# Order of a split piece's matmuls, and what PE waits for ahead of them

## The chip, the cores and the metric

One core of a Trainium2 chip (trn2) runs the whole program. The metric is the device time of one execution in microseconds (us). The engines are named as in the profile: PE (TensorE, matmuls; its weight loads are a row of their own, PEld), DVE (VectorE), ACT (ScalarE), POOL (GpSimd) and SP (SyncE, which here issues the weight transfers). Every engine runs its own stream of instructions in the order in which it was written; the streams meet only at semaphores.

## The reference

Two blocks of a language model on 256 tokens of width 2048, all in float32. Cut to the products that carry the time:

```python
def first_block(x, ...):
    u = x @ w_in                       # 2048 x 10544: RWKV-7, mLSTM and gate columns
    y_r = rwkv7(u_r); y_m = mlstm(u_m) # recurrences over the 256 tokens, 1024 wide each
    mix = (sigmoid(g_r) * (y_r @ w_br) + sigmoid(g_m) * (y_m @ w_bm)) @ w_out
    x = layer_norm(ALPHA * x + mix)
    moe = hier_moe(x, w_rg, w_re, w_gate, w_up, w_down)  # 32 experts, top 2, width 512
    ple = sigmoid(x @ w_pg) * (p @ w_ple)
    return layer_norm(ALPHA * x + moe + ple)

def even_layer(x):                     # chunked attention beside an S5 recurrence
    q, k, v, u, z_a, z_b = split(rmsnorm(x) @ w_in_even)
    return x + concat(attention(q, k, v) * silu(z_a), s5(u, z_b)) @ w_out_even

def odd_layer(x):                      # attention with forget gates, 16 heads of 128
    q, k, v, z, f = split(rmsnorm(x) @ w_in_odd)
    return x + (forgetting_attention(q, k, v, f) * silu(z)) @ w_out_odd
```

After the odd layer comes one more rmsnorm. The result must agree with float32, so a product of two rounded operands is not enough; this is why the kernel below splits operands.

## The kernel before, in words

**Split pieces.** A weight matrix is used in pieces of 256 rows (two k-tiles of 128) by 512 columns, 512 KB each; the first product of the program has one of 288 columns. Of most matrices a piece is split: the high half `hi` is the weight rounded to the engine's fast format fp32r, the low half `lo` is what is left, weight minus `hi`. The tokens `x` (and each later left-hand side: the mixers' outputs, the normed `x1`, the odd layer's `o`) are transposed and split in the same manner into `xh` and `xl`. A product is then three matmuls into one PSUM sum: `xh*hi`, `xh*lo`, `xl*hi`. Split are the first block's `w_in`, `w_br`, `w_bm`, `w_out`, `w_pg`, the even layer's `w_out_even`, and all of the odd layer. Not split are the experts' weights and the even layer's products in (plain f32 there).

**How a piece travels.** SP loads piece j into one of six raw buffers (`sync_program`, line 3245). ACT copies raw to `hi` (event `"hi", j`), DVE subtracts to `lo` (event `"halved", j`); there are three pairs of halves. ACT and DVE wait until PE has made event `"used"` of the piece three before, and SP waits for `"halved"` of the piece six before. In `split_to` (line 208) ACT and DVE do these steps at places written into their programs (`more`, `past`, `ahead_of`: usually two pieces ahead of the result that they work on next), among all their other work: adding up and evicting PSUM, the recurrences' elementwise work, softmax, norms. Both queues are in order.

**How PE takes a piece.** `piece` (line 147) gives the next piece and makes PE wait for its `"halved"`, so for both halves at once. `pieces_a` (line 634) has tokens as the stationary operand and 512 columns moving: 2 blocks of 128 tokens x 2 k-tiles x 3 products = 12 matmuls. `pieces_b` (line 666) has the weights stationary, 128 columns at a time, and the 256 tokens moving: 4 x 2 x 3 = 24 matmuls. In both, the three products of one (block, k-tile) stand one behind the other. `rows_of` (line 721) is the same for a narrow matrix held whole. `wait_ge` (line 49) leaves out a wait whose semaphore value the engine has waited for before. Both piece functions are generators; `some(work, n)` issues the next n pieces of one, so that PE's program is an order written out by hand in which pieces fill the time of other work. The program is built several times, so that what a later line makes known (the order of the pieces, event counts) can be used on an earlier one.

**Waits for tokens.** `start=` lists give `pieces_a` an order of k-tiles for its first column block and the event to wait for ahead of each: `mi.o` (output product of the mixers, `("mi.lo", k // 2)`), `ev.out` and `od.out` (output products of the even and odd layers, `("ev.oT", u)` and `("od.oT", k // 2)`). In the stages "in" (first product, `ur6`) and "moe" (`pl.g0`, after the layer norm) PE turns 512 columns of x with eight transposes (`turn_columns`), waits for the split of an earlier quarter (`in.xTc`, `l1.Tc`: the low half) and then issues pieces on it. DVE makes the low halves with `in.xTc` and so on after the high ones, `in.xTh`, `l1.Th`, `mi.hi` and `od.oTh`.

**Stages in order.** "in" and rwkv, mlstm, mix, then moe (layer norm, `w_pg`, routing, and from some 1015 us to 1940 us of the span 32 experts, whose weights SP loads in 1 MB quarters into ten buffers), even (attention and S5), odd (to the end: `od.q`, `od.k`, `od.v`, then `od.z` between the heads' softmax, then `od.out`).

Of the kernel before, what the change touches and what calls it, by code (L numbers as in the profile page):

```python
# [107 lines left out]
class Tensor(Engine):  # L108
# [38 lines left out]
    def piece(self, name, e, r0, kt, c0, n, rows=128, halved="dve"):  # L147

        w = self.stream
        j = len(w.made)  # L150
        spec = (name, e, r0, kt, c0, n, rows, halved)
        w.made.append(spec)
        if w.known and w.known[j] != spec:
            raise ValueError("the order of the pieces changed")
        self.wait_ge(("halved" if halved else "landed", w.tag, j))
        return j, *w.views(j, spec)


# [189 lines left out]
def build(nc, I, out, plan=None, last=False):  # L348
    with ExitStack() as ctx:
# [141 lines left out]
        x1T = xT  # L491
# [118 lines left out]
        def tensor_program(e):  # L610
# [23 lines left out]
            def pieces_a(p, key, xt, KT, wn, c0, ncols, *after, bias=None, ex=None, of=(0, 1, 2, 3), halves="dve",  # L634
                         start=()):


                split = isinstance(xt, list)
                for ci, c in enumerate(range(0, ncols, 512)):
                    n = min(512, ncols - c)  # L640
                    v = half(p.take(key, ci, of=of))[:, :, 0:n]
                    p.wait_ge(*after)
                    if bias is not None:
                        for b in range(2):
                            p.mm(v[:, b, :], ones[0:1, 0:128], bias[0:1, c:c + n], True, False)
                    steps = start if start and ci == 0 else [(g0, ()) for g0 in range(0, KT, 2)]
                    for i, (g0, ready) in enumerate(steps):
                        p.wait_ge(*ready)
                        j, hi, lo_ = p.piece(wn, ex, 128 * g0, 2, c0 + c, n, halved=split and halves)
                        for b in range(2):  # L650
                            tb = slice(128 * b, 128 * b + 128)
                            for k in range(2):
                                st, sp = bias is None and i + k == 0, i == KT // 2 - 1 and k == 1
                                done = ("used", p.stream.tag, j) if b == 1 and k == 1 else None
                                if split:
                                    xh, xl = [z[g0 + k][:, tb] if isinstance(z, list) else z[:, g0 + k, tb] for z in xt]
                                    p.mm(v[:, b, :], xh, hi[:, k, :], st, False)
                                    p.mm(v[:, b, :], xh, lo_[:, k, :], False, False)
                                    p.mm(v[:, b, :], xl, hi[:, k, :], False, sp, event=done)
                                else:  # L660
                                    p.mm(v[:, b, :], xt[:, g0 + k, tb], hi[:, k, :], st, sp, event=done)
                        if i == KT // 2 - 1:
                            p.names((key, ci))
                        yield

            def pieces_b(key, xt, KT, wn, c0, ncols, *after, first=0, of=(0, 1, 2, 3), halves="dve"):

                split = isinstance(xt, list)
                for ci in range(first, first + ncols // 512):
                    c = c0 + 512 * ci  # L670
                    v = pe.take(key, ci, of=of).rearrange("p (m t) -> p m t", m=4)
                    pe.wait_ge(*after)
                    for g0 in range(0, KT, 2):
                        j, hi, lo_ = pe.piece(wn, None, 128 * g0, 2, c, 512, halved=split and halves)
                        for m in range(4):
                            cm = slice(128 * m, 128 * m + 128)
                            for k in range(2):
                                st, sp = g0 + k == 0 and m % 2 == 0, g0 + k == KT - 1
                                done = ("used", "s", j) if m == 3 and k == 1 else None
                                if split:  # L680
                                    xh, xl = xt[0][:, g0 + k, :], xt[1][:, g0 + k, :]
                                    pe.mm(v[:, m, :], hi[:, k, cm], xh, st, False)
                                    pe.mm(v[:, m, :], hi[:, k, cm], xl, False, False)
                                    pe.mm(v[:, m, :], lo_[:, k, cm], xh, False, sp, event=done)
                                else:
                                    pe.mm(v[:, m, :], hi[:, k, cm], xt[:, g0 + k, :], st, sp, event=done)
                        if g0 == KT - 2:
                            pe.names((key, ci))
                        yield
# [31 lines left out]
            def rows_of(key, wn, xt, n, halves, *after, of=(0, 1, 2, 3)):  # L721
# [5 lines left out]
                for k in range(16):  # L727
                    pe.mm(o, hi[:, k, :], xt[0][:, k, :], k == 0, False)
                    pe.mm(o, hi[:, k, :], xt[1][:, k, :], False, False)
                    pe.mm(o, lo_[:, k, :], xt[0][:, k, :], False, k == 15, event=("used", "s", j) if k == 15 else None)  # L730
                pe.names((key,))

# [474 lines left out]
            def even():  # L1207
# [82 lines left out]
                def scores(u):  # L1290
                    pp = (pe.take("ev.s", u, 0, of=(2, 3)), pe.take("ev.s", u, 1, of=(2, 3)))
                    pe.wait_ge(("ev.q.c", 1), ("ev.k.c", 1))
                    for i in range(2):
                        for part in range(2):
                            for j in (2 * i, 2 * i + 1):
# [4 lines left out]
                                      True, True, event=("ev.s", u, 1) if j == 3 and part else None)  # L1300

                out = pieces_a(pe, "ev.out", oTr, 16, "w_out_even_2", 0, 2048, of=(0, 1),
                               start=[(2 * k, (("ev.oT", u),)) for k, u in
                                      ((0, 0), (1, 1), (2, 2), (4, 4), (5, 4), (6, 5), (7, 5), (3, 3))])
                scores(0)
                some(rest, 1)
# [28 lines left out]
            def odd():  # L1335
# [32 lines left out]
                def scores(u):  # L1368
                    for g2 in range(2):
                        ps = pe.take("od.s", u, g2, of=(2, 3))  # L1370
                        pe.wait_ge(("od.q.c", 3), ("od.k.c", 3))
                        for j in range(2):
# [5 lines left out]

                gates = pieces_b("od.z", hT_, 16, "w_in_odd_2", 6144, 2048, of=(0, 1))
                out = pieces_a(pe, "od.out", oTk, 16, "w_out_odd_2", 0, 2048, of=(0, 1),  # L1380
                               start=[(2 * k, (("od.oT", k // 2),)) for k in range(8)])
                scores(0)
                some(gates, 2)
                for u in range(4):
# [16 lines left out]
                some(out, 30)  # L1401

            pe.stage("in")
            first = pieces_a(pe, "ur6", xT, 16, "w_in", 3072, 288)
            for j, part in enumerate(((0,), (0, 1), (1, 2), (2, 3, 3))):
                turn_columns("in.xT", x, j, (f"landed.in{j}",), ("ident",))
                for i in part:
                    pe.wait_ge(("in.xTc", i))
                    some(first, 1)
            rwkv_inputs()  # L1410
            pe.stage("rwkv")
            rwkv()
# [9 lines left out]
            proj_b("mi.gm", xT, 16, "w_in", 8496, 2048)  # L1422
            proj_b("mi.bm", ymT, 8, "w_bm", 0, 2048, ("ml.Tc", 1))
            outs = pieces_a(pe, "mi.o", xT, 16, "w_out", 0, 2048, of=(0, 1),
                            start=[(2 * k, (("mi.lo", k // 2),)) for k in range(8)])
            some(outs, 16)
            v = pe.take("pl.T", of=(2,)).rearrange("p (k b t) -> p k b t", k=4, b=2)
            pe.wait_ge(("landed.p",))
# [4 lines left out]
            pe.stage("moe")  # L1433
            for c in range(2):
                proj_a(pe, f"pl.e{c}", pT, 2, "w_ple", 512 * c, 512, ("pl.Tc",), of=(2 + c,))
            gates = pieces_a(pe, "pl.g0", x1T, 16, "w_pg", 0, 512, of=(0, 1))
            other = (0, 1)
            for j, part in enumerate(((0,), (0, 1), (1, 2), (2, 3, 3))):
                turn_columns("l1.T", x, j, ("l1.x", j), of=other)
                if j:  # L1440
                    other = (ring.made["l1.T", j][1],)
                for i in part:
                    pe.wait_ge(("l1.Tc", i))
                    some(gates, 1)
            logits_of(other)
            first_of = (ring.made["pl.g0", 0][1],)
            for c in range(1, 4):
# [1956 lines left out]
```

## Time and profile before

| what | before |
|---|---|
| time of three runs | 3013.43, 3017.59, 3017.84 us; median 3017.59 |
| profiled execution, own time | 3016.59 us |
| its span | 3014.8 us |
| mean granted clock of PE | 0.992 |
| PE busy, matmuls | 2872.3 us, 95% of the span |
| PE weight loads (PEld) | 2044.7 us, 68% |
| DVE, ACT, POOL busy | 1525.3 us (51%), 874.0 us (29%), 273.1 us (9%) |
| moved by DMA | 729.94 MB, mean 242 GB/s |

Busy shares are of the whole span, over stages that have different limits; the stages' own shares stand in the page's second part, which cuts the span into 40 slices:

```profile
PE   8999998999999999999999999889999999999998
PEld 6778778999976633333333333258858889998986
DVE  5675555674657422222222222257887465544655
ACT  4532224444434311120111100020002445344553
```

A digit is a slice's busy share in tenths. The weight loads of PE overlap its matmuls, so PEld's time is not added to PE's. A matmul's end in the trace is modelled and can lie later than the start of the next one. "L137" and "L292" are lines of helpers that record every matmul and every tensor_tensor of the program; what a row is for is told by its tiles' shapes and its place in time. An entry such as `[2.12 <-DVE t L292]` on a timeline row says that the engine was idle for 2.12 us ahead of it, and that a DVE operation of line 292 ended the idle time.

### The profile page before, as it was taken

The numbers are of one execution on the slowest core, as the hardware profiler recorded it, in microseconds if no ns is written. First come the engines' busy times: TensorE is split into PE (matmuls) and PEld (weight loads), VectorE is DVE, ScalarE is ACT, GpSimd is POOL, SyncE is SP. The second block draws the span as 40 slices with busy tenths as digits, with TensorE's granted clock in tenths as the row PEclk, the third lists the DMA queues.
The fourth block names the chain that finished last, engine by engine and source line by source line (L and its number), as shares of the span: only waits on it lengthen the run. The fifth ranks groups of instructions, "written<-read, shape, count | busy, mean of one in ns | idle before, by whom it ended". The sixth has DMA issues, their size and how long they took to land.

```text
span 3014.8 us, 42375 instructions
## 1 busy us (share of the span) xinstructions
PE 2872.3 (95%) x18068; PEld 2044.7 (68%) x18068; DVE 1525.3 (51%) x1820; ACT 874.0 (29%) x1075; POOL 273.1 (9%) x252
## 2 busy tenths in 40 slices
PE   8999998999999999999999999889999999999998
PEld 6778778999976633333333333258858889998986
DVE  5675555674657422222222222257887465544655
ACT  4532224444434311120111100020002445344553
POOL 2001111000100000000000000046552000100100
PEclk9999999999999999999999999999999999999999
DMA  7652332356575699999999999954454467888643
GB/s 247 195 163 89 103 95 85 120 175 189 186 234 182 245 421 425 425 425 425 425 425 425 425 425 425 424 195 146 138 154 149 140 176 149 209 190 184 155 157 139
DMA packets 218940, 729.94 MB, mean 242 GB/s; under 512 B 16803, under 2 KB 19425, under 8 KB 168695
## 3 DMA queue, kind: packets, MB, share of 16 engines
q1 hardware_dynamic: 212647, 703.75, 66.7%
q0 software_dynamic: 5008, 21.30, 2.1%
q8 instruction: 144, 2.36, 0.3%
q10 hardware_dynamic: 1088, 2.10, 0.2%
q14 instruction: 53, 0.43, 0.0%
HBM read 721.54 MB, written 2.11 MB: 240 GB/s over the span
## 4 chain that ended last, share of the span: by engine, by line
PE 69%; DVE 13%; DMA 13%; ACT 3%; issue 1%; POOL 0%; DVEq 0%; SPq 0%; ACTq 0%
PE psum L137 68%; DMA t<-in_w_up 12%; DVE t L292 10%; ACT t L263 2%; PE psum L143 2%; DVE t L303 1%; DMA t<-in_w_out 1%; DMA t<-t 0%; ACT t L258 0%; DVE t L307 0%; ACT t L265 0%; DVE t L315 0%; DVE t L311 0%; ACT L263 0%; DVE t L297 0%
## 5 line engine op out<-in xcount | busy, mean ns | idle before, releaser
L137 PE MATMUL psum<-t,t 128*128 128x256 f32 (+10 forms) x17006 | 2787.3, 376 | 94.8 <-DVE t L292 69.3
L137 PEld LDWEIGHTS psum<-t,t 128*128 128x128 f32 (+6 forms) x17006 | 1961.3, 172 | 879.4 <-issue 557.4
L292 DVE TENSOR_TENSOR t<-t,t 128x1024 fp32r<-128x1024 f32 (+6 forms) x681 | 822.5, 1208 | 479.3 <-ACT t L263 421.4
L263 ACT ACTIVATE t<-t 128x1024 fp32r<-128x1024 f32 (+7 forms) x517 | 519.8, 1005 | 748.2 <-PE psum L137 534.1
L292 DVE TENSOR_TENSOR t<-t,psum 128x1024 f32<-128x1024 f32 (+3 forms) x258 | 238.3, 924 | 728.0 <-PE psum L137 446.8
L263 ACT ACTIVATE t<-psum 128x1024 f32<-128x1024 f32 (+5 forms) x265 | 199.6, 753 | 1314.2 <-PE psum L137 1240.5
L337 POOL TENSOR_TENSOR t<-t,t 128x1024 f32<-128x1024 f32 (+8 forms) x125 | 210.7, 1685 | 546.3 <-DVE t L292 396.4
L292 DVE TENSOR_TENSOR t<-psum,t 128x1024 f32<-128x1024 f32 (+6 forms) x123 | 108.5, 882 | 117.6 <-PE psum L137 91.2
L143 PE MATMUL psum<-t,t 128*128 128x128 f32 (+1 forms) x550 | 83.9, 288 | 27.3 <-ACT t L265 8.4
L143 PEld LDWEIGHTS psum<-t,t 128*128 128x128 f32 (+1 forms) x550 | 63.2, 145 | 66.5 <-issue 37.7
L83 POOL DMA_DIRECT2D t<-in_s_bre x1 | 0.6, 563 | 957.6 <-DVE t L315 957.6
L278 DVE COPY t<-psum 128x256 f32<-128x256 f32 (+4 forms) x74 | 38.0, 513 | 53.2 <-PE psum L137 35.3
L311 DVE TENSOR_TENSOR_SCAN t<-t,t 128x256 f32<-128x256 f32 (+1 forms) x65 | 44.7, 688 | 2.2
L263 ACT ACT_TABLE_LOAD x34 | 43.6, 1283 | 4.7 <-issue 1.6
L265 ACT ACTIVATE t<-psum,t 128x256 f32<-128x256 f32 (+1 forms) x72 | 33.9, 470 | 32.7 <-PE psum L137 15.9
L299 DVE TENSOR_SCALAR t<-t,t,t 128x64 f32<-128x64 f32 x128 | 40.2, 314 | 4.6
L137 PE MATMUL psum<-t 64*64 64x64 f32 (+2 forms) x512 | 32.5, 255 | 6.6 <-ACT t L263 5.8
L258 ACT ACTIVATE t<-t,t 128x128 f32<-128x128 f32 (+1 forms) x64 | 29.1, 455 | 25.2 <-DVE t L297 22.9
L137 PEld LDWEIGHTS psum<-t 64*64 64x64 f32 (+2 forms) x512 | 26.6, 161 | 9.8 <-ACT t L263 7.5
L307 DVE TENSOR_REDUCE t<-t 128x4 f32<-128x256 f32 (+9 forms) x42 | 32.3, 769 | 1.5
L303 DVE SCALAR_TENSOR_TENSOR t<-t,t,t 128x512 f32<-128x512 f32 (+3 forms) x48 | 29.6, 618 | 1.9
L83 POOL DMA_DIRECT2D f_rows<-t x1 | 0.6, 565 | 317.9 <-DVE t L311 317.9
(71 smaller groups left out, 287.4 us busy)
## 6 DMA issues: line engine op xcount, KB each, us to landing
t<-in_w_gate SPq DMA_DIRECT2D x128, 1024.0 KB, 16.7
t<-in_w_up SPq DMA_DIRECT2D x128, 1024.0 KB, 18.4
t<-in_w_down SPq DMA_DIRECT2D x128, 1024.0 KB, 17.1
t<-in_w_in SPq DMA_DIRECT2D x160, 512.0 KB, 3.5
t<-in_w_in_odd SPq DMA_DIRECT2D x128, 512.0 KB, 5.5
t<-in_w_in_even SPq DMA_DIRECT2D x96, 512.0 KB, 3.8
t<-in_w_out SPq DMA_DIRECT2D x32, 512.0 KB, 5.3
t<-in_w_pg SPq DMA_DIRECT2D x32, 512.0 KB, 4.3
```

What stands on the lines that cost most here:

```text
L137: ins = self.e.matmul(o, l, r, start=start, stop=stop, skip_group_check=True)
L143: ins = self.e.transpose(o, i, self.ident[0:k, 0:k])
L258: self.put(self.e.activation(o, i, ACT.Exp, bias=bias, scale=1.0, accum_out=sums), event)
L263: self.put(self.e.activation(o, i, f, scale=scale), event)
L265: self.put(self.e.activation(o, i, f, bias=bias, scale=scale), event)
L278: self.put(self.e.tensor_copy(o, i), event)
L292: self.put(self.e.tensor_tensor(o, a, b, op), event)
L299: self.put(self.e.tensor_scalar(o, a, s1, s2, o1, o2), event)
L303: self.put(self.e.scalar_tensor_tensor(out=o, in0=a, scalar=s, in1=b, op0=o1, op1=o2), event)
L307: self.put(self.e.tensor_reduce(o, i, AX.X, op), event)
L311: self.put(self.e.tensor_tensor_scan(o, d0, d1, init, o0, o1), event)
L337: self.put(self.e.tensor_tensor(o, a, b, op), event)
```

## The change

A piece is awaited by its high half alone. Inside a piece all products with `hi` come first, then a wait for the low half, then the products with `lo`. Where tokens have just been split (lists with a third entry), the product with the tokens' high half comes first after a wait for that half, then `xh*lo`, and `xl*hi` last, after a wait for the tokens' low half. The number of matmuls and the tiles are the same, and so are the programs of ACT, DVE, POOL and SP. The event `"used"` of a piece stays on its last matmul.

```diff
-        self.wait_ge(("halved" if halved else "landed", w.tag, j))
+        self.wait_ge(("hi" if halved else "landed", w.tag, j))
...
-                    steps = start if start and ci == 0 else [(g0, ()) for g0 in range(0, KT, 2)]
-                    for i, (g0, ready) in enumerate(steps):
+                    steps = start if start and ci == 0 else [(g0, (), ()) for g0 in range(0, KT, 2)]
+                    for i, (g0, ready, low) in enumerate(steps):
                         p.wait_ge(*ready)
                         j, hi, lo_ = p.piece(wn, ex, 128 * g0, 2, c0 + c, n, halved=split and halves)
-                        for b in range(2):
+                        parts = [(b, k) for b in range(2) for k in range(2)]
+
+                        def tokens(z, b, k):
                             tb = slice(128 * b, 128 * b + 128)
-                            for k in range(2):
+                            return z[g0 + k][:, tb] if isinstance(z, list) else z[:, g0 + k, tb]
+
+                        if not split:
+                            for b, k in parts:
                                 st, sp = bias is None and i + k == 0, i == KT // 2 - 1 and k == 1
-                                done = ("used", p.stream.tag, j) if b == 1 and k == 1 else None
-                                if split:
-                                    xh, xl = [z[g0 + k][:, tb] if isinstance(z, list) else z[:, g0 + k, tb] for z in xt]
-                                    p.mm(v[:, b, :], xh, hi[:, k, :], st, False)
-                                    p.mm(v[:, b, :], xh, lo_[:, k, :], False, False)
-                                    p.mm(v[:, b, :], xl, hi[:, k, :], False, sp, event=done)
-                                else:
-                                    p.mm(v[:, b, :], xt[:, g0 + k, tb], hi[:, k, :], st, sp, event=done)
+                                p.mm(v[:, b, :], tokens(xt, b, k), hi[:, k, :], st, sp,
+                                     event=("used", p.stream.tag, j) if b == 1 and k == 1 else None)
+                        else:
+                            for b, k in parts:
+                                p.mm(v[:, b, :], tokens(xt[0], b, k), hi[:, k, :], bias is None and i + k == 0, False)
+                                if not low:
+                                    p.mm(v[:, b, :], tokens(xt[1], b, k), hi[:, k, :], False, False)
+                            p.wait_ge(("halved", p.stream.tag, j))
+                            for b, k in parts:
+                                p.mm(v[:, b, :], tokens(xt[0], b, k), lo_[:, k, :], False,
+                                     not low and i == KT // 2 - 1 and k == 1,
+                                     event=("used", p.stream.tag, j) if not low and b == 1 and k == 1 else None)
+                            p.wait_ge(*low)
+                            for b, k in parts if low else ():
+                                p.mm(v[:, b, :], tokens(xt[1], b, k), hi[:, k, :], False,
+                                     i == KT // 2 - 1 and k == 1,
+                                     event=("used", p.stream.tag, j) if b == 1 and k == 1 else None)
...
-                        for m in range(4):
-                            cm = slice(128 * m, 128 * m + 128)
-                            for k in range(2):
-                                st, sp = g0 + k == 0 and m % 2 == 0, g0 + k == KT - 1
-                                done = ("used", "s", j) if m == 3 and k == 1 else None
-                                if split:
-                                    xh, xl = xt[0][:, g0 + k, :], xt[1][:, g0 + k, :]
-                                    pe.mm(v[:, m, :], hi[:, k, cm], xh, st, False)
-                                    pe.mm(v[:, m, :], hi[:, k, cm], xl, False, False)
-                                    pe.mm(v[:, m, :], lo_[:, k, cm], xh, False, sp, event=done)
-                                else:
-                                    pe.mm(v[:, m, :], hi[:, k, cm], xt[:, g0 + k, :], st, sp, event=done)
+                        parts = [(m, slice(128 * m, 128 * m + 128), k) for m in range(4) for k in range(2)]
+                        for m, cm, k in parts:
+                            st, sp = g0 + k == 0 and m % 2 == 0, g0 + k == KT - 1
+                            if split:
+                                pe.mm(v[:, m, :], hi[:, k, cm], xt[0][:, g0 + k, :], st, False)
+                                pe.mm(v[:, m, :], hi[:, k, cm], xt[1][:, g0 + k, :], False, False)
+                            else:
+                                pe.mm(v[:, m, :], hi[:, k, cm], xt[:, g0 + k, :], st, sp,
+                                      event=("used", "s", j) if m == 3 and k == 1 else None)
+                        if split:
+                            pe.wait_ge(("halved", "s", j))
+                            for m, cm, k in parts:
+                                pe.mm(v[:, m, :], lo_[:, k, cm], xt[0][:, g0 + k, :], False, g0 + k == KT - 1,
+                                      event=("used", "s", j) if m == 3 and k == 1 else None)
...
                     pe.mm(o, hi[:, k, :], xt[0][:, k, :], k == 0, False)
                     pe.mm(o, hi[:, k, :], xt[1][:, k, :], False, False)
+                pe.wait_ge(("halved", "s", j))
+                for k in range(16):
                     pe.mm(o, lo_[:, k, :], xt[0][:, k, :], False, k == 15, event=("used", "s", j) if k == 15 else None)
...
-                               start=[(2 * k, (("ev.oT", u),)) for k, u in
+                               start=[(2 * k, (("ev.oT", u),), ()) for k, u in
                                       ((0, 0), (1, 1), (2, 2), (4, 4), (5, 4), (6, 5), (7, 5), (3, 3))])
...
                 out = pieces_a(pe, "od.out", oTk, 16, "w_out_odd_2", 0, 2048, of=(0, 1),
-                               start=[(2 * k, (("od.oT", k // 2),)) for k in range(8)])
+                               start=[(2 * k, (("od.oTh", k // 2),), (("od.oT", k // 2),)) for k in range(8)])
...
-            first = pieces_a(pe, "ur6", xT, 16, "w_in", 3072, 288)
+            first = pieces_a(pe, "ur6", xT, 16, "w_in", 3072, 288,
+                             start=[(2 * k, (("in.xTh", k // 2),), (("in.xTc", k // 2),)) for k in range(8)])
             for j, part in enumerate(((0,), (0, 1), (1, 2), (2, 3, 3))):
                 turn_columns("in.xT", x, j, (f"landed.in{j}",), ("ident",))
-                for i in part:
-                    pe.wait_ge(("in.xTc", i))
-                    some(first, 1)
+                some(first, len(part))
...
             outs = pieces_a(pe, "mi.o", xT, 16, "w_out", 0, 2048, of=(0, 1),
-                            start=[(2 * k, (("mi.lo", k // 2),)) for k in range(8)])
+                            start=[(2 * k, (("mi.hi", k // 2),), (("mi.lo", k // 2),)) for k in range(8)])
...
-            gates = pieces_a(pe, "pl.g0", x1T, 16, "w_pg", 0, 512, of=(0, 1))
+            gates = pieces_a(pe, "pl.g0", x1T, 16, "w_pg", 0, 512, of=(0, 1),
+                             start=[(2 * k, (("l1.Th", k // 2),), (("l1.Tc", k // 2),)) for k in range(8)])
             other = (0, 1)
             for j, part in enumerate(((0,), (0, 1), (1, 2), (2, 3, 3))):
                 turn_columns("l1.T", x, j, ("l1.x", j), of=other)
                 if j:
                     other = (ring.made["l1.T", j][1],)
-                for i in part:
-                    pe.wait_ge(("l1.Tc", i))
-                    some(gates, 1)
+                some(gates, len(part))
```

In `pieces_a` a list of `(g0, ready, low)` stands where one of `(g0, ready)` stood; `parts` is the list of (block, k-tile) pairs of a piece.

## Rows read from the trace of the kernel before

**Rows 1.** The page's parts 1 (busy time) and 4 (the chain, by engine).

```profile
PE 2872.3 (95%) x18068; PEld 2044.7 (68%) x18068; DVE 1525.3 (51%) x1820; ACT 874.0 (29%) x1075; POOL 273.1 (9%) x252
...
PE 69%; DVE 13%; DMA 13%; ACT 3%; issue 1%; POOL 0%; DVEq 0%; SPq 0%; ACTq 0%
```

**Rows 2.** Who PE waited for, whole span: total us, times, longest us.

```profile
PE psum L137 <- DVE t L292: 69.3, 122, 3.3
```

**Rows 3.** Stretches, MoE stage: length, busy by engine (PE first), clock, DMA share, GB/s.

```profile
1015.00:1940.00 925.00, 877.31 (x4177) 340.63 (x4177) 249.12 (x428) 106.72 (x138) 2.18 (x4) 1.00 1.00 417
```

**Rows 4.** Groups by form: ACT whole span, PE and PEld 2600 to 2612.

```profile
L263 ACT ACTIVATE t<-t 128x1024 fp32r<-128x1024 f32 x462 | 493.6, 1068 | 602.0 <-PE psum L137 524.6 <-DVE t L292 42.8 <-DMA t<-in_w_out 9.0
...
L137 PE MATMUL psum<-t,t 128*128 128x256 f32 x103 | 12.4, 282 | 0.0
...
L137 PEld LDWEIGHTS psum<-t,t 128*128 128x128 f32 x103 | 12.3, 188 | 0.0
```

**Rows 5.** Timeline, 126 to 132: start, us, engine, operation, [idle before <-its end].

```profile
127.22 3.40 ACT L263 ACTIVATE t<-t 128x1024 fp32r<-128x1024 f32 x3
...
128.31 3.85 DVE L292 TENSOR_TENSOR t<-t,t 128x1024 fp32r<-128x1024 f32 x3 [2.27 <-ACT t L263]
...
129.59 2.59 PE L137 MATMUL psum<-t,t 128*128 128x512 f32 x10 [1.45 <-DVE t L292]
```

**Rows 6.** Timeline, PE alone, 490 to 990: stalls ahead of split pieces.

```profile
529.22 13.17 PE L137 MATMUL psum<-t,t 128*128 128x256 f32 x96 [2.46 <-DVE t L292]
...
577.96 4.65 PE L137 MATMUL psum<-t,t 128*128 128x256 f32 x24 [2.84 <-DVE t L292]
...
630.70 5.96 PE L137 MATMUL psum<-t,t 128*128 128x256 f32 x48 [2.57 <-DVE t L292]
...
637.08 3.11 PE L137 MATMUL psum<-t,t 128*128 128x256 f32 x24 [0.41 <-DVE t L292]
...
782.05 11.66 PE L137 MATMUL psum<-t,t 128*128 128x256 f32 x96 [0.56 <-DVE t L292]
...
845.23 5.15 PE L137 MATMUL psum<-t,t 128*128 128x512 f32 x21 [1.15 <-DVE t L292]
...
916.35 4.41 PE L137 MATMUL psum<-t,t 128*128 128x512 f32 x12 [2.37 <-DVE t L292]
...
973.79 9.30 PE L137 MATMUL psum<-t,t 128*128 128x512 f32 x32 [0.92 <-DVE t L292]
...
983.72 6.56 PE L137 MATMUL psum<-t,t 128*128 128x512 f32 x27 [0.63 <-DVE t L292]
```

**Rows 7.** Timeline, 2790 to 2900: PE's stalls, and the copies from 2839.50.

```profile
2808.90 4.37 PE L137 MATMUL psum<-t,t 128*128 128x256 f32 x24 [2.12 <-DVE t L292]
...
2839.50 2.24 ACT L263 ACTIVATE t<-t 128x1024 fp32r<-128x1024 f32 x2
...
2842.27 0.89 PEld L137 LDWEIGHTS psum<-t,t 128*128 128x128 f32 x7 [0.24 <-DVE t L292]
...
2888.93 11.35 PE L137 MATMUL psum<-t,t 128*128 128x256 f32 x81 [2.11 <-DVE t L292]
```

**Rows 8.** Busy time by stretch, behind the stall at 2808.90.

```profile
2811.70:2813.20 1.50, 1.50 (x9) 1.50 (x8) 1.23 (x2) 1.31 (x3) 1.42 (x2) 0.50 0.18 68
```

**Rows 9.** Timeline, first stage, 4 to 31.

```profile
8.10 1.23 DVE L292 TENSOR_TENSOR t<-psum,t 128x1024 fp32r<-128x1024 f32 x1 [6.64 <-ACT t L263]
...
9.43 1.62 DVE L292 TENSOR_TENSOR t<-t,t 128x576 fp32r<-128x576 f32 x2
...
10.34 3.22 PE L137 MATMUL psum<-t,t 128*128 128x288 f32 x12 [3.33 <-DVE t L292]
...
16.20 1.23 DVE L292 TENSOR_TENSOR t<-psum,t 128x1024 fp32r<-128x1024 f32 x1 [4.21 <-ACT t L263]
...
17.48 1.87 PE L137 MATMUL psum<-t,t 128*128 128x288 f32 x12 [0.78 <-DVE t L292]
```

**Rows 10.** Chain that ended last, 28 to 46: start, us, what.

```profile
34.30 7.18 DMA t<-t
```

## The prediction, made before the change was run

> **What bounds the kernel now.** I read the page's first and fourth parts, then who TensorE (PE) waits for, then the stages, then PE's stalls one at a time beside ACT and DVE. PE is busy for 95% of the span, and the chain that ended last lies on it for 69%, with 13% on DVE and 13% on DMAs [rows 1]. So what PE does not do costs time, and the largest cause of that is DVE's line 292, the line of all its tensor_tensor operations, the subtraction that makes the weights' low half among them: 122 waits, 69.3 us [rows 2]. The MoE stage is another matter: there the DMAs are busy without a pause at 417 GB/s and PE waits for weights [rows 3]. It has no split pieces in its expert loop, so the change can't shorten it, but it can begin earlier. Everything after it is PE again.
>
> How a piece reaches PE: ACT copies the raw weights to the high half (one of 462 copies, 1068 ns each [rows 4]), DVE subtracts (1.23 us in the stalls below), PE starts about 0.05 us after the subtraction. Where PE was early, its wait is in three kinds, and they are worth different amounts.
>
> **What is removed, added and moved.** No matmul is added or removed; each product is only issued in another place of its piece. Two orders could differ in pace, so I looked at an undisturbed stretch: 103 matmuls of 256 columns in 12.4 us, 120 ns each [rows 4], across all three products and four piece borders, each border with a wait. Pace by product or by border is not visible, so reordering costs 0 there, and the second wait per piece, when its semaphore is already up, also costs 0. Bounds: if each of some 460 new waits showed one weight load of 188 ns [rows 4], it would be +86 us; if all PE stalls listed below vanished outright, -40 us. I take 0 for the wait, because the rows show exactly such a wait inside the 120 ns pace.
>
> The Trainium skill, "Advanced Engine Details and Errata", section "Miscellaneous Facts", gives 50-100 ns for a sequencer to read a semaphore; as an estimate, 460 of those are 23 to 46 us, and by that page this change would end between about 3017 and 3040 us. The trace disagrees for a wait that is already fulfilled, since the four borders in [rows 4] leave no such 50 ns.
>
> What replaces a stall: PE starts when the high half is there, works 2/3 of the piece (16 of 24 matmuls at 120 ns, 1.92 us; for 512 columns 8 of 12 at 5.15/21 = 0.245 us [rows 6], about as long) and then needs the low half. Hence the gain at a stall is its start minus the later of "PE free" and "high half ready", unless the low half is more than 1.9 us late; beyond that the piece still ends 1.9 us earlier. The profile's idle is smaller than the loss, since a matmul's modelled length is 282 ns against the pace of 120 [rows 4]: add 0.16 us per stall.
>
> **Kind 1: copy and subtraction both late.** ACT was held by other work, so the subtraction follows the copy at once and PE waits for both. At 129.59 the copy starts at 127.22, the subtraction at 128.31 [rows 5]; PE could start at 128.33: gain 1.26. The same pattern stands at 529.22, 577.96, 630.70, 845.23 and 973.79 [rows 6]. Where an engine that does not wait for PE sets the copy's time, earlier gains are lost there and only 1.26 remains. So four smaller stalls between 498 and 520 count for nothing (ACT's exponentials before 529.22 don't wait for PE), and 529.22 itself is cut to 0.8 by the next DVE result that PE needs at 543. 845.23 follows a weight load that lands late behind a burst of other loads, so the gain of the stall at 818 is swallowed and 1.26 stands for both. 973.79 and its twin 983.72 share one 1.26, because DVE's own chain leads to the second. 637.08 [rows 6] adds 0.6 to 630.70. Sum: 1.26 + 0.8 + 1.26 + 1.86 + 1.26 + 1.26 = 7.7 us.
>
> **Kind 2: only the subtraction late.** DVE was at other work while the high half lay ready. At 782.05 PE is idle for 0.56 [rows 6], 0.72 with the correction; three of these (also at 794.27 and 806.49) make 2.2. At 299.30 a stall of about 1 us gives only 0.2, as PE's next step there waits for a DVE result that queues behind two more subtractions. The stretch 2790-2900 is richest: 2808.90, a run of small stalls up to 2842.27, the same run again 32 us later, and 2888.93 [rows 7]. At 2808.90 PE can start 2.3 earlier and the low half is 0.4 beyond its 1.92, and after the stall the granted clock is 0.50 [rows 8], 1.2 GHz, which made this piece 4.37 us long [rows 7] where 24 such matmuls otherwise take 3.11 [rows 6]; with 0.4 us of standing I expect it to stay at full. The next piece then waits for its own copy, so I count 2.66. The run of small stalls merges into one limit, the copy behind ACT's softmax work: the first of the two copies from 2839.50 ends at 2840.56, so the piece that starts at 2842.27 [rows 7] could start at 2840.61: 1.66, twice. At 2888.93 it is 1.92 + 1.4 of clock = 3.3. Sum of the stretch 2.66 + 3.32 + 3.3 = 9.3, of which 2.2 is clock.
>
> **Kind 3: tokens' low part.** In the first stage the first piece waits for token copy, token subtraction (8.10-9.33) and the weights' subtraction (9.43 on), and starts at 10.34 [rows 9]. Now 4 of its 12 matmuls go before both: 1.0. Three times (17.48 is the first) PE waits until the tokens' subtraction (16.20 for 1.23) has ended [rows 9]; now the 8 matmuls with the high tokens fill that: 0.78 + 0.16 each, 2.8. What is late next: at 43.68 a subtraction stands behind DVE's wait for a transfer of 7.18 us [rows 10], which moves earlier only if the busy DMAs let it; if not at all, the 1.9 of above survives, say 2.0; if wholly, 3.8 and the stall of about 0.5 there, 4.3. I take 3.5. At 916.35 [rows 6] the same change of tokens saves 1.2, and the steps after it, DVE's own, come 1.2 earlier with it. The two other lists that now name the high part wait for data that is early anyway (no stall beside them): 0.
>
> **Sum.** Before the MoE stage 7.7 + 2.2 + 0.2 + 3.5 + 1.2 = 14.8; the MoE stage is as long as before but starts 14.8 earlier; 1940-2790 has no stall of this sort; the last stretch 9.3; the tail after the last matmul 0. Together 24.1 us. The profiled execution took 3016.59 us (span 3014.8), 1.0 below the median of 3017.59, so 3016.6 - 24.1 = 2992.5, and against the median **2993.5 us**.
>
> On other queues: the transfer queue waits for the end of the subtraction before it reuses a raw buffer, ACT and DVE wait for the end of a piece before they reuse a half; neither event moves later. Behind the new wait on PE stand only the rest of its own piece and what stood behind that piece anyway. While PE runs the first 2/3, nothing that it holds back could have started before.
>
> **Rivals.**
> (a) The earlier start is lost in the MoE stage. For it: DMA share 1.00 there [rows 3]; if the loads, not PE, fixed when that stage ends, the 14.8 go. Against it: the loads of that stage follow PE's releases of buffers before it, and the DMAs are not full before about 1000. Time: 3017.6 - 9.3 = 3008.
> (b) ACT and DVE take back more than I saw: their queues are in order and half of the stalls end on work that doesn't wait for PE. Half of 24: 3005.
> (c) Slower. The mid-piece wait stops the weight loads from running ahead, in every split piece. Price 188 ns [rows 4] times 460 = 86 us: 3017.6 - 24 + 86 = 3080. It decides from 24.1 / 460 = 52 ns per piece. Against it stands the pace in [rows 4]. The Trainium skill, "TensorE: Matmul & The Clock Gate", section "Part 2: What happens when you issue a matmul", says that loads are pulled ahead of running matmuls; it does not say that a fulfilled wait ends this, and nothing here shows that it does.
> (d) It does nothing: PE merely stands in the middle of a piece instead of before it. That needs low halves over 1.9 us later than the high ones at most stalls; in the rows it is 1.2. About 3016.
> (e) More: the clock also stays up at other stalls (577.96 is followed by a slow piece of 4.65 us [rows 6]) and the cuts I made don't apply: 35 us, 2982.
>
> **How the numbers follow.** Chances: forecast 0.69, (a) 0.07, (b) 0.12, (c) 0.03, (d) 0.03, (e) 0.06. The forecast's own range is 2987 to 3000: the first stage's 2.0 to 4.3, the clock's 2.2, and a few us for kind 1. Taking in most of (a), (b) and (e), 2984 to 3007 holds about 8 in 10 with something to spare. What a measurement of this kernel can tell from no change is about 0.2%, 6 us: faster by more than that 0.93 (forecast, (b), (e), nearly all of (a)), within it 0.04, slower 0.03.
>
> **What would show it.** Right: in the changed profile PE's wait for line 292 falls from 69.3 to about 45; 129.59's stall is about 1.2 shorter; the three stalls of 782-806 are gone; the undisturbed stretch still runs at 120 ns; the piece after 2808 is no longer 4.37 us; the MoE stage begins about 15 us earlier and lasts as long. Wrong: a gap in the middle of pieces whose halves were long ready (c), PE's start of the MoE stage earlier but its end not (a), or waits of the old length for line 292 a few matmuls later (b, d).

## The result: 2991.5 us, 0.84% faster

The changed kernel takes 2991.5 us (median of four runs, 2988.44 to 2995.02) against 3017.49 us before; ratio 0.9916, 95% interval [0.9903, 0.9928]. Forecast were 2993.5 us. Five more runs of it on another occasion have a median of 2992.72 us. The first profiled execution is the longest of its four: 2995.02 us, span 2993.3 us.

The page's parts 1 and 4 of the kernel after, against [rows 1], and whom PE waited for in it (total us, times, longest us), against [rows 2]:

```profile
PE 2867.2 (96%) x18068; PEld 2042.5 (68%) x18068; DVE 1525.9 (51%) x1820; ACT 874.4 (29%) x1075; POOL 276.4 (9%) x252
...
PE 72%; DMA 12%; DVE 12%; ACT 3%; issue 1%; SPq 0%; DVEq 0%; POOL 0%; ACTq 0%
```

```profile
PE psum L137 <- DVE t L292: 39.7, 95, 2.6
PE psum L137 <- ACT t L263: 25.5, 36, 2.0
```

Before, the second of these lines was:

```profile
PE psum L137 <- ACT t L263: 15.2, 26, 1.2
```

Work is the same, instruction for instruction; the wait for DVE fell from 69.3 to 39.7 us, while that for ACT, whose copy now comes last at many stalls, rose from 15.2 to 25.5; together they fell by 19.3 us. DVE runs the same 1820 operations in the same order in all these kernels (but for two subtractions that e6 and e7 put earlier, ahead of 50 us), so the n-th of one trace can be held against the n-th of another. This is when it ends compared with the trace before (us, minus is earlier), at eleven such operations; "again" is the second profile of the changed kernel, e1 to e7 are the experiments below; the first column is the time in the trace before. The last two rows are the time that PE was granted half clock (1.2 GHz; the rest is 2.4), summed over the records:

| at | after | after, again | e5 | e1 | e2 | e4 | e7 |
|---|---|---|---|---|---|---|---|
| 32 | -3.6 | -4.0 | -3.4 | 0.0 | 0.3 | -3.7 | -3.0 |
| 61 | 0.0 | -0.8 | -1.7 | 0.6 | 0.4 | -2.0 | -3.8 |
| 560 | 0.6 | -1.9 | -5.8 | 0.4 | 1.7 | -4.2 | -5.7 |
| 650 | -3.3 | -5.7 | -9.5 | 2.5 | 1.8 | -7.6 | -12.8 |
| 769 | -4.1 | -6.5 | -10.3 | 2.5 | 1.8 | -7.6 | -13.7 |
| 859 | -8.4 | -11.1 | -13.5 | 2.3 | 1.1 | -11.6 | -17.7 |
| 1008 | -11.1 | -13.3 | -15.6 | 2.7 | 1.4 | -13.9 | -20.1 |
| 1946 | -10.9 | -13.5 | -15.7 | 2.6 | 1.3 | -13.5 | -20.1 |
| 2784 | -11.2 | -13.8 | -15.9 | 3.2 | 1.2 | -14.2 | -20.6 |
| 2862 | -15.9 | -18.7 | -20.9 | 2.2 | -3.6 | -17.8 | -25.8 |
| 2923 | -21.5 | -24.1 | -26.2 | 2.2 | -9.1 | -21.7 | -31.4 |
| half clock, 14 to 1000 (before: 23.9) | 27.3 | 27.3 | 20.5 | 30.7 | 27.3 | 17.1 | 20.5 |
| half clock, 2050 to 2970 (before: 6.8) | 0 | 0 | 0 | 3.4 | 0 | 0 | 0 |

Two things are to be seen. The gain arises where it was forecast: in steps before 1008, none from there to 2784, and then 10.2 us in 140. And the executions of one kernel differ by some 2 us before 1008; the odd stage does not (10.24, 10.30 and 10.32 from 2784 to 2923 in the columns after, again and e5).

Stretches of the trace after (length, busy by engine with PE first, clock, DMA share, GB/s): the MoE stage, eleven us earlier than in [rows 3], and a stretch of the first stage:

```profile
1004.00:1929.00 925.00, 876.98 (x4177) 340.58 (x4177) 249.01 (x428) 106.85 (x138) 2.18 (x4) 1.00 1.00 417
45.20:48.40 3.20, 3.20 (x9) 2.42 (x9) 2.90 (x4) 1.06 (x1) 0.00 (x0) 0.50 0.83 238
```

PE's timeline after (start, us, engine, operation, idle before and what ended it). The stalls of [rows 4 to 7] answer to these lines:

```profile
127.98 3.77 PE L137 MATMUL psum<-t,t 128*128 128x512 f32 x15 [0.33 <-ACT t L263]
...
527.64 3.10 PE L137 MATMUL psum<-t,t 128*128 128x256 f32 x24 [2.02 <-ACT t L263]
...
577.30 3.12 PE L137 MATMUL psum<-t,t 128*128 128x256 f32 x24 [1.58 <-ACT t L263]
...
627.27 17.98 PE L137 MATMUL psum<-t,t 128*128 128x256 f32 x149 [1.32 <-ACT t L263]
...
775.83 36.34 PE L137 MATMUL psum<-t,t 128*128 128x256 f32 x279
...
906.79 3.02 PE L137 MATMUL psum<-t,t 128*128 128x512 f32 x12 [1.21 <-ACT t L263]
...
972.71 11.63 PE L137 MATMUL psum<-t,t 128*128 128x512 f32 x52 [0.62 <-ACT t L263]
...
2805.78 6.59 PE L137 MATMUL psum<-t,t 128*128 128x256 f32 x41 [0.36 <-DVE t L292]
...
2870.82 9.39 PE L137 MATMUL psum<-t,t 128*128 128x256 f32 x77 [0.20 <-DVE t L292]
```

Where both copy and subtraction were late, PE now waits for ACT, and about 1.25 us less: 2.84 became 1.58 (577.96, now 577.30). The same holds where tokens were late (916.35, now 906.79: 2.37 became 1.21). Where only DVE was late the stall is gone: 279 matmuls run through from 775.83 to 812, where three stalls stood. The stalls that were 2.12 and 2.11 at 2808.90 and 2888.93 are 0.36 and 0.20, in the middle of a piece.

### The profile page after: what moved, and what is told of

It is laid out like the page before. It is cut to its first block, busy times and chain, and to the rows that moved or that the text cites. A ratio compares the mean times of both kernels' runs of the same rounds, so it can differ in the third digit from the quotient of the medians.

```text
span 2993.3 us, 42351 instructions
## 1 busy us (share of the span) xinstructions
PE 2867.2 (96%) x18068; PEld 2042.5 (68%) x18068; DVE 1525.9 (51%) x1820; ACT 874.4 (29%) x1075; POOL 276.4 (9%) x252
## 3 DMA queue, kind: packets, MB, share of 16 engines
HBM read 721.54 MB, written 2.11 MB: 242 GB/s over the span
## 4 chain that ended last, share of the span: by engine, by line
PE 72%; DMA 12%; DVE 12%; ACT 3%; issue 1%; SPq 0%; DVEq 0%; POOL 0%; ACTq 0%
PE psum L137 70%; DMA t<-in_w_up 10%; DVE t L292 9%; ACT t L263 2%; PE psum L143 2%; DVE t L303 1%; DMA t<-in_w_out 1%; ACT t L265 1%; DMA t<-t 1%; DVE t L311 0%; DVE t L307 0%; DMA t<-in_w_in 0%; ACT L263 0%; DVE t L315 0%; DVE t L299 0%
## 5 line engine op out<-in xcount | busy, mean ns | idle before, releaser
L137 PE MATMUL psum<-t,t 128*128 128x256 f32 (+10 forms) x17006 | 2781.1, 376 | 75.6 <-DVE t L292 39.7
L265 ACT ACTIVATE t<-psum,t 128x256 f32<-128x256 f32 (+1 forms) x72 | 33.9, 471 | 33.9 <-PE psum L137 15.9
L137 PEld LDWEIGHTS psum<-t 64*64 64x64 f32 (+2 forms) x512 | 27.2, 165 | 11.1 <-ACT t L263 7.5
## 6 DMA issues: line engine op xcount, KB each, us to landing
t<-in_w_down SPq DMA_DIRECT2D x128, 1024.0 KB, 17.1
```

The lines of the kernel that those rows point to most:

```text
L137: ins = self.e.matmul(o, l, r, start=start, stop=stop, skip_group_check=True)
L265: self.put(self.e.activation(o, i, f, bias=bias, scale=scale), event)
```

## The experiments

**e1: the order alone.** The changed kernel's order of products, the waits of before.

```diff
-        self.wait_ge(("hi" if halved else "landed", w.tag, j))
+        self.wait_ge(("halved" if halved else "landed", w.tag, j))
...
-    start=[(2 * k, (("od.oTh", k // 2),), (("od.oT", k // 2),)) for k in range(8)])
+    start=[(2 * k, (("od.oT", k // 2),), (("od.oT", k // 2),)) for k in range(8)])
```

(the same in the lists of `ur6`, `mi.o` and `pl.g0`)

> The changed kernel's order of products inside every split piece, but both halves of the weights (and of the tokens) are awaited ahead of the piece, as before. Theory: the gain is all in what PE waits for at the start of a piece and the order is free, so no stall gets shorter: 3017 us within 3, PE's wait for DVE line 292 stays near 69 us, MoE begins as before within a few us of clock. Rival (the order itself runs faster, by fewer changes between operands or by a steadier clock): below 3010.

3017.25 us, ratio 1.0002 [0.9992, 1.0011]. Whom PE waited for:

```profile
PE psum L137 <- DVE t L292: 69.9, 122, 3.3
```

122 waits and 69.9 us, as before: the order is worth nothing by itself, the wait is everything. It also prices the clock: e1 was 2.7 us later at 1008 with 6.8 us more at half clock, e2 (the same code up to there) 1.4 us with 3.4 us more. A us at half clock before MoE costs some 0.4 us, as an estimate from these two; single stretches agree: the trace after lost 1.6 us at its 3.4 us of half clock at 212, and won back 1.5 where the trace before had such a stretch, at 393.7.

**e2: the odd layer alone.** Only pieces of products named `od.` wait for the high half alone.

```diff
-        self.wait_ge(("hi" if halved else "landed", w.tag, j))
+        self.wait_ge(("hi" if halved and late else "halved" if halved else "landed", w.tag, j))
...
-    j, hi, lo_ = pe.piece(wn, None, 128 * g0, 2, c, 512, halved=split and halves)
+    j, hi, lo_ = pe.piece(wn, None, 128 * g0, 2, c, 512, halved=split and halves, late=key.startswith("od."))
```

> The new order everywhere, but the wait for the high half alone only in the odd layer's products (od.*); all others await both halves first. Theory: gains of the two ends of the program are independent and simply add: the odd stage gains the 10.2 us that the two traces show there, the stages before MoE nothing: 3017.5 - 10.2 = 3007.3 us, within 3. Rival (the odd stage's gain depends on where the earlier shift put PE against the transfers, or is mostly a matter of the clock): a gain in the last stretch under 7 us or over 13.

3006.2 us, 0.9966 [0.9952, 0.9980]; the last stretch gains 1.20 + 9.10 = 10.3 us, as in the changed kernel. The two ends of the program add.

**e3: weights alone.** The token lists' third entries are empty and their waits those of before.

```diff
-    start=[(2 * k, (("in.xTh", k // 2),), (("in.xTc", k // 2),)) for k in range(8)])
+    start=[(2 * k, (("in.xTc", k // 2),), ()) for k in range(8)])
```

(the same in the other three)

> The changed kernel without the lists that put the tokens' low part last: a piece on freshly split tokens waits for both token halves, then for the weights' high half alone. Theory: in the trace after, the token lists have kept only the 1.4 us at the layer norm ahead of MoE (916 us), since the first stage's 3.9 us were gone at 62 us: 2991.5 + 1.4 = 2993 us, with the first stage 3 to 4 us later at 32 us and no later at 62 us. Rival (the token lists carry what the prediction gave them, 3.5 + 1.2): 2996, with the lag still there at 62 us.

2993.23 us, 0.9919 [0.9902, 0.9936]. At 32 us it led by 0.7 only, but at 61 by 1.3, so the lists kept nothing in the first stage. From 899 to 944 it lost 1.1 where the changed kernel gained 1.4; but it had 6.8 us at half clock from 905.7 on. The changed kernel had none there; two traces that had 3.4 us, as the trace before had, gained 1.0 (again and e5). Against those e3 is 2.1 short with 3.4 us more, 1.4 us by the price. So the time agrees with the 2993 expected, but its interval takes in the rival's 2996 as well, and the 0.7 us that are left for the lists at the layer norm can't be told from 0 by one execution.

**e4: half the cover.** Ahead of the wait for the low half stands one product in place of two.

```diff
                             for m, cm, k in parts:
                                 pe.mm(v[:, m, :], hi[:, k, cm], xt[0][:, g0 + k, :], st, False)
-                                pe.mm(v[:, m, :], hi[:, k, cm], xt[1][:, g0 + k, :], False, False)
...
                             pe.wait_ge(("halved", "s", j))
                             for m, cm, k in parts:
                                 pe.mm(v[:, m, :], lo_[:, k, cm], xt[0][:, g0 + k, :], False, False)
+                            for m, cm, k in parts:
+                                pe.mm(v[:, m, :], hi[:, k, cm], xt[1][:, g0 + k, :], False, g0 + k == KT - 1, ...)
```

> As the changed kernel, but only the product of the tokens' high half with the weights' high half stands ahead of the wait for the low half (8 of 24 matmuls, 0.96 us, in place of 16, 1.92 us); the tokens' low half times the weights' high half comes last. Theory: the work ahead of the second wait is what covers the subtraction of 1.23 us. In the trace after, 29 pieces would then stand longer in their middle, 0.25 to 1.0 us each, 14.3 us if all added up; about 8 to 13 of it remain where several share one limit: 3000 to 3005 us. Rival (PE only has to start the piece; any cover will do, as the later work waits for ACT and DVE anyway): 2991.5 within 3.

2998.49 us, 0.9941 [0.9925, 0.9958]: by medians 6 to 7 us slower than the changed kernel, though the intervals touch, and short of the 3000 to 3005 expected. The odd stage, which repeats to 0.1 us, shows it without doubt: it gains 7.5 us in place of 10.3. The stalls in the middle of pieces are longer, on PE's timeline of e4 (0.36 and 0.20 us in the lines above, now 0.47 and 1.16):

```profile
2802.30 25.34 PE L137 MATMUL psum<-t,t 128*128 128x256 f32 x192 [0.47 <-DVE t L292]
...
2869.63 15.57 PE L137 MATMUL psum<-t,t 128*128 128x256 f32 x129 [1.16 <-DVE t L292]
```

So cover counts. The estimate was too large: 6 to 7 us came by medians where 8 to 13 were expected, 2.8 of them in the odd stage. That consecutive pieces share one limit is a likely reason, not a shown one.

**The changed kernel again**, for the clock.

> The changed kernel once more, beside the next three, for the stretches of half clock: theory: which stalls lower the granted clock differs from one execution to the next. In the first trace after, the clock fell at 45.1 us and the first stage's lead was 0 at 62 us; in the run with the short cover it did not fall there and 2.0 us were left. So here 2991.5 us within 3, and at 62 us a lead of 0 or of 2.0, by the clock at 45 us. Rival (the lead of 2.0 in that run came from its order): a lead of 0 with the clock up at 45 us.

2992.72 us, 0.9921 [0.9908, 0.9935]. The clock fell again, at 44.2, and of the lead of 4.0 us 0.8 were left: between the two values expected, as the transfer that DVE awaits there ended 0.8 us earlier this time (41.0 against 41.8). In e4 and e5, with stalls of 2.27 and 2.19 us there like the 2.58 and 2.27 of the changed kernel, it did not fall, and 2.0 and 1.7 were left (the transfer ended at 40.4 and 41.6). Stretch of the kernel again, then one of e5:

```profile
44.30:47.50 3.20, 3.20 (x9) 2.52 (x8) 2.96 (x3) 1.06 (x1) 0.00 (x0) 0.50 0.83 225
```

```profile
44.50:48.00 3.50, 3.50 (x17) 2.84 (x16) 3.20 (x4) 1.19 (x2) 0.00 (x0) 1.00 0.75 187
```

9 matmuls of 512 columns in 3.2 us at half clock, 17 in 3.5 at full: this is worth some 1.4 us.

**e5: the price of a fulfilled wait.** The wait for the high half is repeated ahead of every matmul that uses it.

```diff
+    def again(self, event):
+        if event in self.counts.known:
+            name, value = self.counts.known[event]
+            self.e.wait_ge(self.counts.sem(name), value)
...
+                                pe.again(("hi", "s", j))
                                 pe.mm(v[:, m, :], hi[:, k, cm], xt[0][:, g0 + k, :], st, False)
+                                pe.again(("hi", "s", j))
                                 pe.mm(v[:, m, :], hi[:, k, cm], xt[1][:, g0 + k, :], False, False)
```

> The changed kernel with the wait for the high half repeated ahead of every matmul that uses it, always fulfilled by then: some 5,200 waits more. Theory (a fulfilled wait in the middle of a piece costs nothing): 2991.5 us within 3, and 120 ns per matmul of 256 columns as before. Rival (c) of the prediction (a wait stops weight loads from being pulled ahead): at the 52 ns at which it would have turned the sign, 5,200 x 0.052 = 270 us more, 3262 us; at 188 ns 3970 us.

2995.32 us, 0.9931 [0.9915, 0.9946], 2.6 us from the changed kernel beside it, within the intervals; even as a cost that is 0.5 ns for each of 5,200 waits, and some 2 ns between the far ends of the two intervals. In the trace of e5 4,769 of the added waits stand on weight loads and 411 are instructions of their own, 51 ns each, while the matmuls go on. The groups by form at 2589 to 2601, first of the kernel after and then of e5, agree with [rows 4] in 103 matmuls and 12.4 us:

```profile
L137 PE MATMUL psum<-t,t 128*128 128x256 f32 x103 | 12.4, 281 | 0.0
```

```profile
L137 PE MATMUL psum<-t,t 128*128 128x256 f32 x103 | 12.4, 281 | 0.0
```

The Trainium skill's figure of 50-100 ns for a semaphore read ("Advanced Engine Details and Errata", section "Miscellaneous Facts") would make 260 to 520 us of these waits, an estimate from that page; the 51 ns agree with it for the waits that stand alone, but the time does not show such a sum, and the measurement decides.

**e6: the first stage.** DVE makes two more low halves ahead of its wait for a transfer.

```diff
-                    v.past(4, f"ur{ci}", 0)
+                    v.past(6 if ci == 6 else 4, f"ur{ci}", 0)
                     v.wait_ge(("landed.shift", ci), ("landed.mu",))
```

> The changed kernel, with DVE making the low halves of pieces 12 and 13 ahead of its wait for the transfer at 41 us (six pieces past ur6 in place of four). Theory: in the first stage the lead of 3.9 us at 32 us is given back only because the low half of piece 12 stands behind that wait, and PE stands 2.75 us in the middle of the piece; without that the lead at 62 us is 3 to 4 us: 2988 us. Rival (the weights' transfers or ACT hold the stage anyway): a lead of 2 or less at 62 us, 2990 to 2992.

2987.31 us, 0.9902 [0.9887, 0.9917], and a lead at 61 us of 5.05 us. The profiled execution is by far the longest of its four (2994.96 us, the others 2987.04 to 2987.49): it got nothing at the stall of 577.96, with half clock from 569 to 576, and lost 3.1 us between 1946 and 2784, where it had 6.8 us more at half clock than the trace before. PE's timeline there, first of the kernel after, then of e6:

```profile
37.72 3.66 PE L137 MATMUL psum<-t,t 128*128 128x512 f32 x15
43.96 7.42 PE L137 MATMUL psum<-t,t 128*128 128x512 f32 x24 [2.58 <-DVE t L292]
```

```profile
34.70 15.56 PE L137 MATMUL psum<-t,t 128*128 128x512 f32 x66
```

After, PE stands 2.58 us in the middle of piece 12, and its next 24 matmuls take 7.42 us; in e6 it runs through, so neither the weights' transfers nor ACT hold it there.

**e7: three copies earlier as well.**

```diff
                     a.ahead_of("ml.e", b)
+                    if b == 0:
+                        a.more(1)
                     a.wait_ge(("ml.cols",), ("ml.e", b))
...
                 decays(1)
+                a.more(1)
                 gate(1)
...
                 std("ml", sm2[:, 6], sm2[:, 5])
+                a.ahead_of("mi.gr", 3)
+                a.more(1)
                 gate(3)
```

> As e6, and ACT makes the copies of three pieces earlier: piece 117 ahead of the first exponentials (PE stands 2.2 us for it at 525 us in the trace after), 128 ahead of the second gate (1.7 us at 575), 143 ahead of the fourth (1.5 us at 625). Theory: what is left of those stalls is the copy, late behind ACT's other work; 5.4 us on top of e6, and some clock, so 2980 to 2984 us. Rival (DVE is late next: its subtractions or its own chain take the place): under 2 us on top of e6.

2985.1 us (2984.63 to 2986.36, all below each of the 2992.15 to 2993.74 of the changed kernel beside it), 0.9896 [0.9881, 0.9911]: the fastest of all, 7.6 us under the changed kernel, but only 2.2 under e6 where 5.4 and some clock were expected, and outside the 2980 to 2984. PE's and ACT's timeline of e7 shows why:

```profile
524.97 2.00 ACT L265 ACTIVATE t<-psum,t 128x256 f32<-128x256 f32 x4
527.06 3.41 ACT L263 ACTIVATE t<-t 128x1024 fp32r<-128x1024 f32 x3
...
528.17 5.97 PE L137 MATMUL psum<-t,t 128*128 128x256 f32 x48 [1.91 <-ACT t L263]
...
617.77 22.40 PE L137 MATMUL psum<-t,t 128*128 128x256 f32 x186
```

The stalls at 577 and 627 are gone; against the trace of e5 they gave 1.9 and 1.5 us, as expected. The one at 525 only moved on by a piece, with ACT's exponentials still ahead of the next copy, and its 2.2 us did not come.

## Why the prediction was right, and the term that was not

**The waits and the order.** Both were costed at 0, and nothing else could be measured (e1, e5). Rival (c) is out: 0.5 ns a wait, some 2 at the far end, where it needed 52.

**The cover.** Two products in front of the second wait, 1.92 us against a subtraction of 1.23: e4 shows that with 0.96 us part of the gain is lost again.

**The terms.** From the first profile after, against its forecast: 630.70 with 637.08 1.9 for 1.86; 782 to 806 2.5 for 2.2; 845.23 with its neighbour at 818 1.85 for 1.26; 916.35 1.4 for 1.2 (1.16 of idle time by the rows; 1.0 in the second profile and in e5, which had 3.4 us at half clock there as before); 973.79 and 983.72 1.3 for 1.26; 299.30 0.3 for 0.2; 577.96 2.8 for 1.26, since the slow piece behind it (4.65 us in [rows 6]) now ran at full clock, 3.12 us. 129.59 gave 1.2 for 1.26: ACT's lead goes from 0.35 us ahead of the stall to 1.56 behind it, at 145. In the first profile it was lost again at once: the half clock that follows began at 147.5 in place of 151.3 and lasted 6.8 us in place of 3.4, and at 166 DVE was 0.1 later than before. The second profile lost it in the same way (6.8 us from 146.6); in e5, with 3.4 us there, DVE kept it at 166 (2.1 us ahead of the stall, 3.3 behind it). 529.22 gave about 0.4 for 0.8, and then the clock fell at 543. The odd stage gave 2.3 for 2.66, 2.3 and 2.2 for 1.66 each, 3.4 for 3.3: 10.2 for 9.3. MoE began 11.1 earlier, took 925 us at 417 GB/s as before and ended 10.9 earlier: rival (a) is out, and by the time (b) and (d) are too. Of (e) the clock at 577.96 came true, and nothing like the 35 us in all.

**The term that failed is the first stage**, 3.5 us with 2.0 to 4.3 as its ends; measured were 0.0, 0.8 and 1.7 in three profiles of these waits. The lead of 3.6 to 4.0 at 32 us came as worked out. But the transfer of [rows 10], for which DVE waits at 41, did not move with it, which was the lower end; and then the longer stall of 2.2 to 2.6 us, in the middle of the piece, was followed by half clock in two of four executions that had it (by the estimate above some 1.4 us), which took most of the rest. Where the clock stayed up (e4, e5), 2.0 and 1.7 were left, the lower end: the 3.5 counted on a transfer that comes earlier, and it did not follow. The prediction counted the clock as a gain at stalls that become shorter and left out that a lead makes a stall longer where the awaited thing stays. With e6, where that wait no longer holds a low half, the lead is kept.

**The clock** explains most of the spread between executions. From 14 to 1000 us the first profile after had 3.4 us more at half clock than the profile before, by e1 and e2 1.4 us: 11.1 + 1.4 = 12.5, against 14.8 forecast; the second 13.3 + 1.4 = 14.7; e5, with 3.4 us less, 15.6 - 1.4 = 14.2. The clock of the first stage is in these sums, so it does not come on top of that term. In all 21.5, 24.1 and 26.2 us were measured in three profiles of these waits, 26.0 and 24.5 by medians, so 24.1 is as near as one execution can tell. That it came so near is in part luck: 577.96 gave 1.5 us more than forecast, 818 with 845.23 0.6, the odd stage 0.9, and these made up for the first stage.

What stays open: which stalls lower the clock. The same stall in the first stage did so twice and twice not.

## What to carry to other kernels

If an operand arrives in parts, let the engine start on the part that is there and put the second wait as late as the work allows; what it hides is the time of the work in front of the second wait, and the gain at each stall is found by asking what is late next. A wait that is fulfilled cost PE nothing that could be measured here, while it had matmuls to run, so waits can be as fine as the data. A lead ahead of something that does not move, as a transfer or another engine's own chain, is only a longer wait there: put what the leading engine needs ahead of that wait.

## What was not expected of the hardware

Executions of one kernel differ by up to 8 us (3011.41 to 3018.37 before, 2988.44 to 2995.02 after, 2987.04 to 2994.96 in e6), in large part, as an estimate, through the granted clock: 17.1 to 30.7 us at half clock before MoE in ten profiles, at some 0.4 us of time for each. Some of it comes near the same places in nearly every trace (near 147, 515 and 565 us). One place, 393.7 in the trace before, was near 212 in the traces after and in e1 and e2, which have the waits of before there, so that move is not the change's.
